# A convolution's input projection: weight units multiplied unsplit in float32, depthwise taps on VectorE

### What does this kernel compute?

```python
def _conv_mixer(h, w_in, b_in, dw_w, dw_b, ln_g, ln_b, w_out, b_out):
    u = h @ w_in + b_in                      # (256, 2048) @ (2048, 4096)
    a, gt = jnp.split(u, 2, axis=-1)
    u = a * jax.nn.sigmoid(gt)
    u = lax.conv_general_dilated(            # depthwise, causal, 31 taps
        u, dw_w[:, None, :], window_strides=(1,),
        padding=[(CONV_WIDTH - 1, 0)],
        dimension_numbers=('NWC', 'WIO', 'NWC'),
        feature_group_count=D_MODEL) + dw_b
    u = jax.nn.silu(_layer_norm(u, ln_g, ln_b))
    return u @ w_out + b_out
```

### What was edited?

Six of the eight units of each chunk of this projection are no longer split: TensorE multiplies the loaded float32 weights by the float32 activations (`x_whole`), one matmul for three, and a slot of these units is free when TensorE has used it. For all chunks but the last, all 31 taps run on VectorE, 62 instructions a chunk instead of 50, with none on TensorE and no joining addition; ScalarE writes the start value of a chunk's sum (`shift_act`) from the third chunk on. The last chunk keeps its 19 taps on TensorE. The diff, cut to its core (`rounds` counts the split units alone; `normed_ready` waits for the unsplit or the split activations):

```diff
-PE_TAPS = 6
+CV_WHOLE = 6
+        with ExitStack() as s:
+            x_whole = sb("x_whole", [P, UK * CV_WHOLE, T], scope=s)
...
+        def slot_free(sp, s, k):
+            if s.whole(k - SLOTS):
+                sp.wait_ge(unit_used, s.units(k + 1 - SLOTS))
+            else:
+                sp.wait_ge(lo_ready, s.rounds(k + 1 - SLOTS))
...
         def round_units(act, s, first, last, beside=None):
             for k in range(first, last):
-                act.wait_ge(raw_loaded[s.slot(k)], s.loads(k))
-                ...
+                if not s.whole(k):
+                    act.wait_ge(raw_loaded[s.slot(k)], s.loads(k))
+                    ...
         def rest_units(dve, s, first, last, between=None, times=0, beside=None):
             for k in range(first, last):
-                dve.wait_ge(hi_ready, s.units(k + 1))
-                dve.tensor_tensor(w_lo[:, s.slot(k), :], ...)
+                if not s.whole(k):
+                    dve.wait_ge(hi_ready, s.rounds(k + 1))
+                    dve.tensor_tensor(w_lo[:, s.slot(k), :], ...)
...
-                pe.wait_ge(lo_ready, s.units(k + 1))
-                hi = w_hi[:, s.slot(k), :].rearrange("p (t n) -> p t n", n=width)
+                whole = s.whole(k)
+                if whole:
+                    pe.wait_ge(raw_loaded[s.slot(k)], s.loads(k))
+                    halves_loaded(pe, s, k)
+                else:
+                    pe.wait_ge(lo_ready, s.rounds(k + 1))
+                hi = (raw if whole else w_hi)[:, s.slot(k), :].rearrange("p (t n) -> p t n", n=width)
...
-                            steps = [(wh, ah), (wh, al), (wl, ah)]
+                            steps = [(wh, x_whole[:, kt, :])] if whole else [(wh, ah), (wh, al), (wl, ah)]
...
             for g in range(NG):
...
+                if u == NF_CONV and g < CV_WHOLE:
+                    continue
                 dve.wait_ge(nf_hi, NG * u + g + 1)
...
+        def shift_act(act, c):
+            act.wait_ge(ln_shift, 1)
+            for b in range(CV_B):
+                ins = act.activation(cv[:, CV_B * c + b, :], ln_m[:, 0, :], ACT.Identity, bias=parm("dw_b", CV_B * c + b))
+            ins.then_inc(cv_begun, 1)
...
-                for k in range(SLOTS):
-                    round_units(act, s, SLOTS + k, SLOTS + k + 1, beside if c == 0 else None)
-                    if c:
-                        diag_act(act, c - 1, n * k // SLOTS, n * (k + 1) // SLOTS)
+                round_units(act, s, SLOTS, s.size, beside if c == 0 else None)
...
-                    steps = CV_B * (TAPS - PE_TAPS)
-                    spread = 4 * s.size
-                    rest_units(dve, s, *ahead(s), lambda n: tap_dve(dve, c - 1, n), spread)
+                    done = 0
+                    for k, taps_ahead in zip(range(*ahead(s)), (10, 20, 40, 50, 54, 57, 60, CV_B * TAPS)):
+                        for n in range(done, taps_ahead):
+                            tap_dve(dve, c - 1, n)
+                        done = taps_ahead
+                        rest_units(dve, s, k, k + 1)
                     glu(c)
-                    for n in range(spread, steps):
-                        tap_dve(dve, c - 1, n)
-                    taps_add(dve, c - 1)
...
             for c in range(1, CV_C):
                 multiply(pe, spot("conv_in", c), x_hi, x_lo, True, ...)
-                taps_pe(pe, c - 1)
                 if c >= 3:
                     sums_pe(pe, c - 3)
             sums_pe(pe, CV_C - 3)
-            taps_pe(pe, CV_C - 1)
+            taps_pe(pe)
```

More of the change, by code:

```diff
@@ L78, in __init__ @@
         self.start = {}
+        self.whole = None
     def lay(self, name, sizes, times=1):
@@ L86, in spot, with is_whole, whole_ahead, __init__ @@
         u, ch, sizes = self.start[name]
-        return Spot(u + sum(sizes[:c]), ch + c, sizes[c], loops)
+        return Spot(self, u + sum(sizes[:c]), ch + c, sizes[c], loops)
+    def is_whole(self, u):
+        first, chunks, size, count = self.whole
+        return first <= u < first + chunks * size and (u - first) % size < count
+    def whole_ahead(self, u):
+        first, chunks, size, count = self.whole
+        d = min(max(u - first, 0), chunks * size)
+        return d // size * count + min(d % size, count)
 class Spot:
-    def __init__(self, unit, chunk, size, loops):
-        self.unit, self.chunk, self.size = unit, chunk, size
+    def __init__(self, plan, unit, chunk, size, loops):
+        self.plan, self.unit, self.chunk, self.size = plan, unit, chunk, size
         self.loops = loops
@@ L103, in units, with number, whole, rounds @@
         return at(self.unit + k, *[(r, u) for r, u, _ in self.loops])
+    def number(self, k):
+        return self.unit + k + sum(r * u for r, u, _ in self.loops if isinstance(r, int))
+    def whole(self, k):
+        return self.plan.is_whole(self.number(k))
+    def rounds(self, k):
+        return at(self.unit + k - self.plan.whole_ahead(self.number(k)), *[(r, u) for r, u, _ in self.loops])
     def loads(self, k):
@@ L184, in build_program @@
     plan.chunk += FFN_C
+    plan.whole = (plan.unit, CV_C, 8, CV_WHOLE)
     plan.lay("conv_in", [8] * CV_C)
@@ L469, in build_program @@
         cv_tap = sem("cv_tap")
+        cv_begun = sem("cv_begun")
         cv_diag = sem("cv_diag")
@@ L510, in load_chunk, with halves_loaded @@
                 if s.unit + k >= SLOTS:
-                    sp.wait_ge(lo_ready, s.units(k + 1 - SLOTS))
+                    slot_free(sp, s, k)
                 sp.dma_start(raw[:, s.slot(k), :].rearrange("p (t n) -> p t n", n=width),
                              src).then_inc(raw_loaded[s.slot(k)], 16)
-        def halves_loaded(act, s, k):
+        def halves_loaded(eng, s, k):
             u = s.units(k)
@@ L519, in halves_loaded @@
             if 0 <= u < 8 * CV_C:
-                act.wait_ge(raw_half[s.slot(k)], 16 * (u // SLOTS + 1))
+                eng.wait_ge(raw_half[s.slot(k)], 16 * (u // SLOTS + 1))
         def round_units(act, s, first, last, beside=None):
             for k in range(first, last):
-                act.wait_ge(raw_loaded[s.slot(k)], s.loads(k))
[L525 to L528, removed]
+                if not s.whole(k):
+                    act.wait_ge(raw_loaded[s.slot(k)], s.loads(k))
+                    halves_loaded(act, s, k)
+                    if s.unit + k >= SLOTS:
+                        act.wait_ge(unit_used, s.units(k + 1 - SLOTS))
+                    act.activation(w_hi[:, s.slot(k), :], raw[:, s.slot(k), :], ACT.Copy).then_inc(hi_ready, 1)
                 if beside is not None:
@@ L534, in rest_units @@
             for k in range(first, last):
-                dve.wait_ge(hi_ready, s.units(k + 1))
-                dve.tensor_tensor(w_lo[:, s.slot(k), :], raw[:, s.slot(k), :], w_hi[:, s.slot(k), :].bitcast(F32),
-                                  ALU.subtract).then_inc(lo_ready, 1)
+                if not s.whole(k):
+                    dve.wait_ge(hi_ready, s.rounds(k + 1))
+                    dve.tensor_tensor(w_lo[:, s.slot(k), :], raw[:, s.slot(k), :], w_hi[:, s.slot(k), :].bitcast(F32),
+                                      ALU.subtract).then_inc(lo_ready, 1)
                 n, of = k - first, last - first
@@ L574, in multiply @@
                         for i, (l, r) in enumerate(steps):
-                            mm = pe.matmul(o, l, r, start=first and i == 0, stop=end and i == 2, skip_group_check=True)
+                            mm = pe.matmul(o, l, r, start=first and i == 0, stop=end and i + 1 == len(steps), skip_group_check=True)
                 mm.then_inc(unit_used, 1)
@@ L671, in build_program @@
         NF_SQUARES = (0, 8, 24)
+        NF_SPLITS = (0, NG, NG + NG - CV_WHOLE)
         def nf_columns(c):
@@ L754, in nf_hi_act @@
                     for kt in (2 * g, 2 * g + 1):
-                        ins = act.activation(x_hi[:, kt, :], nf_x[:, kt, :], ACT.Identity, bias=shift(kt))
+                        to = x_whole[:, kt, :] if u == NF_CONV and g < CV_WHOLE else x_hi[:, kt, :]
+                        ins = act.activation(to, nf_x[:, kt, :], ACT.Identity, bias=shift(kt))
                 ins.then_inc(nf_hi, 1)
@@ L780, in nf_split_dve, with normed_ready @@
                     rest_units(dve, s, k, k + 1)
+        def normed_ready(pe, u, g):
+            if u == NF_CONV and g < CV_WHOLE:
+                pe.wait_ge(nf_hi, NG * u + g + 1)
+            else:
+                pe.wait_ge(nf_split, NF_SPLITS[u] + g + 1 - (CV_WHOLE if u == NF_CONV else 0))
         def shift1(kt):
@@ L1155, in multiply_kv @@
             for u in range(s.size):
-                pe.wait_ge(lo_ready, s.units(u + 1))
+                pe.wait_ge(lo_ready, s.rounds(u + 1))
                 hi = w_hi[:, s.slot(u), :].rearrange("p (t n) -> p t n", n=width)
@@ L1532, in delta_pe @@
             ins.then_inc(dn_out_rms, 1)
[L1534 to L1543, removed]
-            for n in range(first, last):
[L1546 to L1557, removed]
```

(67 more changed lines are left out.)

### What does the profiler show before the change?

The page is one execution under the profiler, slowest core; times in us unless marked ns, Lnnn a source line. Parts: engine busy times, 40 slices in busy tenths (PEclk is TensorE's granted clock), DMA queues, the critical chain, the costliest instruction groups (busy, mean ns, idle before and its releaser), DMA issues.

```text
span 2748.9 us, 47705 instructions
## 1 busy us (share of the span) xinstructions
PE 2672.2 (97%) x18608; PEld 2498.8 (91%) x18608; DVE 1869.3 (68%) x2106; ACT 1255.4 (46%) x1563; POOL 80.8 (3%) x172
## 2 busy tenths in 40 slices
PE   7999999999999999999999989998989999999998
PEld 6999998999998888998899879997889898898997
DVE  5675647777778877776577658999665555555554
ACT  6544436433344445554344456446554334344342
POOL 1000000000010000000000000000000000000000
PEclk9999999999999998999999999999999999999999
DMA  5543436888989875776677644442545665656654
GB/s 185 176 119 97 131 100 208 302 301 286 321 312 319 284 251 200 262 238 220 194 263 236 225 147 142 141 141 76 183 149 185 195 184 186 190 182 192 188 185 153
DMA packets 269377, 553.17 MB, mean 201 GB/s; under 512 B 17025, under 2 KB 54962, under 8 KB 267954
## 3 DMA queue, kind: packets, MB, share of 16 engines
q1 hardware_dynamic: 249698, 442.06, 49.9%
q0 software_dynamic: 18720, 102.77, 11.1%
q10 hardware_dynamic: 816, 6.29, 0.6%
HBM read 548.96 MB, written 2.10 MB: 200 GB/s over the span
## 4 chain that ended last, share of the span: by engine, by line
PE 83%; DVE 11%; ACT 2%; issue 2%; DMA 1%; POOL 0%; POOLq 0%; DVEq 0%; ACTq 0%
PE sums L575 76%; DVE cv L1582 5%; PE small L1434 3%; DVE w_lo L536 3%; DMA mod_raw<-in_mod_w_dram 1%; DVE mod_acc L1124 1%; PE small L1136 1%; ACT w_hi L528 1%; PE sums L1170 0%; PE small L695 0%; PE small L1447 0%; PE small L1441 0%; PE small L656 0%; PE small L1207 0%; PE sums L1164 0%
## 5 line engine op out<-in xcount | busy, mean ns | idle before, releaser
L536 DVE TENSOR_TENSOR w_lo<-raw,w_hi 128x1024 fp32r<-128x1024 f32 x838 | 1019.7, 1223 | 762.7 <-ACT w_hi L528 759.9
L528 ACT ACTIVATE w_hi<-raw 128x1024 fp32r<-128x1024 f32 x838 | 885.1, 1059 | 1375.1 <-PE sums L575 1299.2
L575 PE MATMUL sums<-x_hi,w_hi 128*128 128x256 f32 x4112 | 1179.8, 287 | 12.0 <-issue 5.4
L575 PE MATMUL sums<-x_lo,w_hi 128*128 128x256 f32 x4112 | 1170.1, 285 | 0.0
L575 PE MATMUL sums<-x_hi,w_lo 128*128 128x256 f32 x4112 | 1169.8, 284 | 0.0
L575 PEld LDWEIGHTS sums<-x_hi,w_hi 128*128 128x128 f32 x4112 | 796.1, 194 | 18.3 <-issue 12.0
L575 PEld LDWEIGHTS sums<-x_lo,w_hi 128*128 128x128 f32 x4112 | 796.5, 194 | 1.6 <-issue 1.2
L575 PEld LDWEIGHTS sums<-x_hi,w_lo 128*128 128x128 f32 x4112 | 795.8, 194 | 0.0
L575 PE MATMUL sums<-w_hi,y_hi 128*128 128x512 f32 x928 | 364.9, 393 | 6.8 <-issue 6.6
L575 PE MATMUL sums<-w_lo,y_hi 128*128 128x512 f32 x928 | 363.3, 392 | 0.0
L575 PE MATMUL sums<-w_hi,y_lo 128*128 128x512 f32 x928 | 363.3, 391 | 0.0
(11 more groups left out here) (349 smaller groups left out, 1934.8 us busy)
## 6 DMA issues: line engine op xcount, KB each, us to landing
raw<-in_mlp_w_dram SPq DMA_DIRECT2D x256, 512.0 KB, 4.0
raw<-in_w_in_dram SPq DMA_DIRECT2D x198, 512.0 KB, 4.2
mod_raw<-in_mod_w_dram POOLq DMA_DIRECT2D x128, 768.0 KB, 5.4
raw<-in_w_up_dram SPq DMA_DIRECT2D x128, 512.0 KB, 4.0
raw<-in_w_down_dram SPq DMA_DIRECT2D x64, 512.0 KB, 4.5
raw<-in_conv_w_in_dram SPq DMA_DIRECT2D x128, 256.0 KB, 3.2
raw<-in_w_o_dram SPq DMA_DIRECT2D x32, 512.0 KB, 5.9
raw<-in_conv_w_out_dram SPq DMA_DIRECT2D x32, 512.0 KB, 3.9
```

The source lines that it names most:

```text
L528: act.activation(w_hi[:, s.slot(k), :], raw[:, s.slot(k), :], ACT.Copy).then_inc(hi_ready, 1)
L536: dve.tensor_tensor(w_lo[:, s.slot(k), :], raw[:, s.slot(k), :], w_hi[:, s.slot(k), :].bitcast(F32), ALU.subtract).then_inc(lo_ready, 1)
L575: mm = pe.matmul(o, l, r, start=first and i == 0, stop=end and i == 2, skip_group_check=True)
```

### How fast was the old version?

| | before |
|---|---|
| median of three runs | 2754.44 us (2752.89 to 2760.27) |
| the profiled execution: time / span of the profile | 2750.5 us / 2748.9 us |
| TensorE matmul / VectorE / ScalarE busy, share of the span | 97% / 68% / 46% |
| granted TensorE clock, mean over the span | 0.984 of full speed |
| chain that ended last: TensorE / VectorE | 83% / 11% |

### What did the forecast say?

VectorE and TensorE, both nearly full, were taken to bound each chunk. Six chunks gaining 2.5 us (15 us) plus 0.5 behind the last, the first two about offset: 2754.4 - 15.5, about 2739 us, range 2732 to 2749.

### Faster or slower?

New time over old: 0.9960, so close to no change.

| | before | changed |
|---|---|---|
| median | 2754.42 us (2752.89 to 2760.27, 6 runs) | 2743.36 us (2738.40 to 2746.45, 6 runs) |
| ratio to before, 95% interval | | 0.9960 (0.9947 to 0.9972) |
| profiled execution: time / span | 2750.5 / 2748.9 us | 2738.4 / 2736.8 us |

A forecast was written before the change was run, and what follows sets the result against it.

The forecast's parts named there:

- The main cause: Convolution's input projection, middle chunks: VectorE and TensorE both shrink, to about 28.3 us a chunk with the handover, against 30.8.
- The price of an unsplit matmul: TensorE's products: 0.43 us unsplit against 0.36 for a split triple, so 26.4 us a chunk instead of 23.05.
- 2.5 us in each of the six chunks from the second to the last: Input projection: each of these chunks falls from 30.8 to about 28.3 us, 15 us in all.
- The first two chunks: Limited by TensorE, 3.4 us dearer each, about offset by taps gone between them, earlier start and ScalarE's moved h copy.
- The 0.5 us behind the last gate: Behind the last chunk: VectorE no longer has its left-over 18 taps, worth perhaps 0.5 us; TensorE's 38 tap matmuls stay.
- The rival: Raw slots freed later, by TensorE: a chunk showing a 3.2 us landing costs 31.5, total about 2764 us; slower 0.06.

### Why was the prediction right, and where its sum was wrong?

**The main cause is as forecast: the change trades work between two engines that were both full, and both come out shorter.** A chunk is measured from the moment at which VectorE applies one chunk's gate to the next such moment. Before, a middle chunk took 30.8 us, with VectorE busy for 30.6 of them and TensorE for 30.2. The change takes six `w_lo` passes of 1.14 us from VectorE and gives it twelve taps of 0.395 us; it makes TensorE's products dearer, 26.5 us instead of 23.05 a chunk, and takes six taps for each of two blocks, 5.2 us, from it. Measured: 27.7 to 28.3 us a chunk, 29.6 in the fourth, which had been the longest before too (32.0), and 13.0 us less over the five from the second gate to the seventh; 2.5 us each were forecast and 2.6 came. Each half alone is a loss: with the taps moved and all units split a chunk took 34.7 us, VectorE full, and the kernel 2785.0 us; with the units unsplit and the taps left a chunk took 33.4 us, TensorE full, and the kernel 2775.9 us.

**The price of an unsplit matmul was right.** It was read from the taps, which were plain float32 already: two passes of 0.215 us for 256 columns, 0.43 us against 0.36 for the three split ones. The forecast 26.4 us a chunk were measured as 26.47.

**The step that failed: "2.5 us in each of the six chunks from the second to the last".** It held for five and failed in the last. Its step grew from 30.81 to 32.66 us, because VectorE makes the first four `w_lo` passes of the next matrix, the convolution's output projection, ahead of the last gate, and that matrix is still split: six passes are left in this chunk, not two. The diff showed it, since a chunk's loop runs four units ahead. Moving these passes behind the gate brought the step to 31.2 us only, for ScalarE rounds the same four units ahead of the gate; with both moved it fell to 28.1, and 2.0 of these 4.5 us were lost again between the gate and the next matrix.

**The first two chunks do not offset their price.** Forecast: each 3.4 us dearer, made good by the taps that no longer stand between them, by an earlier start and by ScalarE's pass over h (3.9 us), moved away from the second chunk's end. Measured: 3.8 us more to the first gate (3.0 against a second profile of before) and 2.3 more to the second, with 0.9 us from the earlier start. The taps between them were counted twice, as they had stood behind the second chunk's products, in the step already priced. The pass over h did leave the path: VectorE's gate now follows 0.5 us behind the second chunk's products instead of 5.3. But this step is VectorE's now: 62 taps and two passes fill 27.7 us where 25.9 had been enough. The other 0.56 us of this step's 28.26 go with TensorE's clock. Behind a 1.95 us wait for a `w_lo` it ran for about 3 us at the lower level, 1.2 GHz, and VectorE then stood idle for 0.48 us ahead of the gate. With the last chunk's early `w_lo` passes and roundings moved behind its gate the same wait was there, the clock stayed at 2.4 GHz, and the step was 27.70 us; with the `w_lo` made earlier as well the wait was gone, and the step was 27.70 us again. So the wait cost nothing by itself. In these two kernels the clock stayed up in the fourth chunk too, and the five middle chunks took 140.5 us instead of 142.0.

**The other terms.** The 0.5 us behind the last gate were 0.56; a wait of 0.28 us of TensorE's sums for VectorE's joining addition, which stood there before, is gone. The rival, transfers that come late since TensorE frees the slots, did not show: no wait of TensorE for a transfer stands in the stage, and the landing time stayed at 3.2 us. Only with the last chunk's early `w_lo` passes moved away did a transfer, of the next matrix and 6.08 us long, come to stand ahead of the gate.

**What stays open.** By the stage the gain is 6.5 us in one pair of profiles and 7.4 against a second profile of before; the timed medians give 11.1, with an interval from 7.7 to 14.6 (0.9972 and 0.9947 of 2754.4). The kernel before itself moves: two later series of it had medians of 2755.1 and 2752.1 us. The rest lies ahead of the stage, in code that is the same but for the `w_lo` passes and roundings of three units, for which nothing waited. There the first profile of before reached the stage 5.3 us later than the changed kernel; but the same code reached it at 1636.8 us in a second profile of before, and between 1630.8 and 1641.0 in six kernels with the change or parts of it. That covers the rest without a cause in the change, and does not prove that there is none. So the sum for the stage was wrong by 8 to 9 us (15 and 0.5 forecast, 6.5 to 7.4 found), more than half of it. That the median lies only 4.4 us from the forecast is luck in part: the time ahead of the stage, which the forecast did not count, hid about half of the error. With the stage's gain alone the time would be about 2747 to 2748 us, near the slow end of the range (2749).

### What carries over to other kernels?

Where two engines are both full, price the change on each of them and take the larger, chunk by chunk: ask of the first and the last chunk what they hold that the middle ones don't, above all the work done ahead for the next stage. A wait that shows on one engine costs nothing while another is full from end to end; look for the engine without a gap. When the difference is half a per cent, compare stretches between two fixed events in the traces, and look whether the stretch ahead of the change moved as well.

### What was not expected of the hardware?

The steps from gate to gate repeat within 0.02 us between two profiles of the kernel before, where the granted clock was full in all of them, while the start of the same stage moves by 10 us among kernels with almost the same code ahead of it. The granted clock, averaged over the whole execution, roughly goes with it: 0.988 in the kernels that got there at 1630.8 and 1634.1 us, 0.984 in those that got there at 1639.3 and 1641.0. The same wait of TensorE, 1.95 us, was followed by 3 us at half clock in one kernel and by none in another.

Plain float32 costs TensorE 0.430 us for 256 columns where one fp32r matmul costs 0.120, 3.6 times as much. The Trainium skill, in FP8 and Floating Point Precision, section TensorE Precision Notes, gives true float32 as four passes through the array. The ratio of 3.6 is near that; the trace shows two records for each matmul, 0.215 us apart, so it agrees in the time and not in the count of records.
